# First block of a fused decoder-layer kernel: unscaled products with the norm applied to their sums, two-part loads and a new split of work between engines

## What was changed

x is loaded contiguously, from one array for each block, in two halves that alternate with two halves of the first unit's weights; the table of gains goes ahead of them on the same queue. ScalarE makes the high half of x times its gain, unscaled by the root, VectorE makes the squares and the low halves of x and of the first unit's weights, and the first unit is multiplied by halves of the contraction, with the ones matmuls of the sum of squares between and after them. The root is written to SBUF and each of block 0's eight units is multiplied by it in place in PSUM, ahead of the convolution. The gate rows of block 0 come from unscaled x and from weights that GpSimd scaled by the gain, behind unit 2. GpSimd makes the low halves of the other weights in pieces of 512 columns. The order of the steps of block 0 is new, and the table of logarithm and exponential is loaded at the start.

```diff
--- before.py
+++ after.py
@@ -93,10 +93,10 @@
 
 
     kv = lambda j, *fs: [("kv", j, f) for f in fs]
-    s = [("sq",), ("dm", 0), ("rr", 0), ("ws", 0), ("xn", 0), ("xs", 0), ("xl",), ("ba", 0), ("ws", 1)] + kv(0, 0)
-    s += [("ws", 2), ("ws", 3), ("bt", 0)] + kv(0, 1) + [("st", 2)] + kv(0, 2) + [("st", 3), ("ws", 4), ("ws", 5), ("st", 1), ("rr", 1), ("dg", 1)]
-    s += kv(0, 3) + [("ws", 6), ("dm", 1)] + kv(0, 4) + [("ws", 7), ("xn", 1), ("conv", 0, 0)] + kv(0, 5)
-    s += kv(0, 6) + [("ba", 1), ("xs", 1), ("st", 4)] + kv(0, 7) + [("bt", 1), ("st", 5), ("rr", 2), ("dg", 2)]
+    s = [("xs", 0), ("ws", 0), ("ws", 1)] + kv(0, 0) + [("dm", 0), ("rr", 0), ("ws", 2)] + kv(0, 1) + [("ws", 3), ("st", 2)] + kv(0, 2)
+    s += [("ba", 0), ("st", 3), ("ws", 4), ("ws", 5)] + kv(0, 3) + [("st", 1), ("rr", 1), ("dg", 1), ("bt", 0)] + kv(0, 4)
+    s += [("ws", 6), ("ws", 7), ("dm", 1)] + kv(0, 5) + [("xn", 1), ("conv", 0, 0)] + kv(0, 6) + [("ba", 1), ("xs", 1), ("st", 4)]
+    s += kv(0, 7) + [("bt", 1), ("st", 5), ("rr", 2), ("dg", 2)]
 
     s += kv(1, 0) + [("conv", 0, 1)] + kv(1, 1) + [("dm", 2), ("st", 6)] + kv(1, 2) + [("xn", 2), ("st", 7), ("st", 8), ("rr", 3)] + kv(1, 3)
     s += [("dg", 3), ("xs", 2)] + kv(1, 4) + [("ba", 2), ("conv", 1, 0)] + kv(1, 5) + [("dm", 3), ("bt", 2), ("xn", 3)] + kv(1, 6)
@@ -221,6 +221,7 @@
     dg = sb("dg", [P, W3])
     ss, rcol = (sb(n, [P, 12]) for n in ("ss", "rcol"))
     raws = sb("raws", [P, 1832])
+    wg, ones0 = part(raws, 1024, KT, 32), raws[:, 1280:1280 + P]
     kraw, kswap, vA = (raws[:, LAST * i:LAST * i + LAST] for i in range(3))
     zT = part(raws, 3 * LAST, 4, R)
     rawq = part(raws, 3 * LAST + 4 * R, 4, 3 + P)
@@ -288,8 +289,8 @@
     stat = lambda c: at_[:, D * (c % 3):D * (c % 3) + D]
     stat_rows = lambda c: DS if c == 8 else P
     stat_in = lambda c: (f"t{c % 3}", 16 * (c // 3) + (16 if c % 3 else 0))
-    sq0 = part(kT, 0, KT, W0)
-    pieces = [[(w_hi0[:, D * f:D * f + D], D * f)] for f in range(6)] + [[(w_hi6[:], 6 * D)], [(w_hi7a[:], 7 * D), (w_hi7b[:], 7 * D + 512)]]
+    sq0, x_raw = part(kT, 0, KT, W0), hp(2)
+    pieces = [[(w_hi0[:, o:o + D // 2], o) for o in (0, D // 2)]] + [[(w_hi0[:, D * f:D * f + D], D * f)] for f in range(1, 6)] + [[(w_hi6[:], 6 * D)], [(w_hi7a[:], 7 * D), (w_hi7b[:], 7 * D + 512)]]
     w_split = [[(hi, w_lo_[:, o:o + hi.shape[-1]], kvw_[:, o:o + hi.shape[-1]]) for hi, o in feature] for feature in pieces]
     memT = part(hpre, 0, KT, MEM)
     ckT, cv = part(hpre, 0, BH, MEM), part(hpre, 1024, 2, 512)
@@ -319,9 +320,9 @@
     sg, sgt = part(big, 2048, 2, R), part(big, 2048 + 2 * R, 2, 2, R)
     osq, orr, otm = (part(big, 4096 + 512 * i, BH, P) for i in range(3))
 
-    names = """k_in k2_in v_in wba_in x_in0 x_in0b x_in1 x_in2 x_in3 t0 t1 t2 kvw0 kvw0b kvw1 kvw2 kvw3 xh_ok xl_ok wh_ok sq_ok wl2_ok d_in c_in w0 w1 w2
+    names = """k_in k2_in v_in wba_in x_in0 x_in0b x_in2 x_in3 t0 t1 t2 kv0a kv0b kv1 kv2 kv4 kv6 xh_ok xl_ok wh0_ok wh_ok wg_ok sq_ok wl2_ok d_in c_in w0 w1 w2
         w3 w4 w5 panel gemm out0 out1 out2 init own_dve own_pool ss_ok rr_ok dg_ok n_mm xn_ok ba_mm ba_cp bt_mm
-        silu nd_ok nl_ok nr_ok gr_ok kn_mm rk_ok kn_ok par_z par_e par_l par_g par_m par_x par_ok rd_ok kk_mm vt_mm rb_mm e_rd
+        silu nd_ok nl_ok gr_ok kn_mm rk_ok kn_ok par_z par_e par_l par_g par_m par_x par_ok rd_ok kk_mm vt_mm rb_mm e_rd
         e_ok vb_ok at_ok ac_ok wz_ok wc_ok xc_ok we_ok xe_ok xe2_ok vtk_ok tail_ok qcv qsl rope_ok as_mm as_d as_m as_e as_n
         at_mm at_cp av_mm av_ok cs_n kq_mm kq_rb kq_e kq_ok qd_c qd_s qd_mm qd_r qd_ok dp_rd dp_d dp_e dp_ok dx_ok dw_ok dk_ok
         du_ok do_ok ds_ok dn_r don_ok da_m da_e da_n dt_cp dv_ok dm_m dm_e dm_n dmt_cp dmv_ok y_mm y_cp x5_mm xf_ok w_ok
@@ -375,8 +376,6 @@
 
     @block.sync
     def _(sp):
-        xw = io["xw"]
-
         def token_rows(c):
 
             if c > 3:
@@ -387,27 +386,30 @@
         def kv_weights(f0, f1, landed):
             sp.dma_start(kvw[:, f0:f1], io["kvw"][:, f0:f1]).then_inc(sem[landed], 16)
 
-        for k, half_in in ((0, "x_in0"), (4, "x_in0b")):
-            sp.dma_start(hp(0)[:, k:k + 4], xw[:, k:k + 4, 0:W0]).then_inc(sem[half_in], 16)
+        sp.dma_start(vec[:], io["vec"]).then_inc(sem["v_in"], 16)
+        for k, half_in, landed in ((0, "x_in0", "kv0a"), (4, "x_in0b", "kv0b")):
+            sp.dma_start(x_raw[:, k:k + 4], io["xw0"][:, k:k + 4]).then_inc(sem[half_in], 16)
+            sp.dma_start(kvw[:, 0, k:k + 4], io["kvw"][:, 0, k:k + 4]).then_inc(sem[landed], 16)
         sp.dma_start(kc[:, 0:K_FIRST], io["k_const"][:, 0:K_FIRST]).then_inc(sem["k_in"], 16)
-        kv_weights(0, 1, "kvw0")
+        kv_weights(1, 2, "kv1")
         sp.dma_start(wba[:], io["wba"]).then_inc(sem["wba_in"], 16)
-        kv_weights(1, 2, "kvw0b")
-        kv_weights(2, 4, "kvw1")
+        kv_weights(2, 4, "kv2")
         token_rows(2)
         token_rows(3)
-        kv_weights(4, 6, "kvw2")
+        kv_weights(4, 6, "kv4")
         token_rows(1)
-        kv_weights(6, 8, "kvw3")
-        sp.dma_start(hp(1), xw[:, :, 256:256 + W0]).then_inc(sem["x_in1"], 16)
+        kv_weights(6, 8, "kv6")
+        sp.wait_ge(sem["xh_ok"], 1)
+        sp.dma_start(hp(1), io["xw1"]).then_inc(sem["x_in0"], 16)
         token_rows(4)
         token_rows(5)
         sp.dma_start(kc[:, K_FIRST:], io["k_const"][:, K_FIRST:]).then_inc(sem["k2_in"], 16)
-        sp.dma_start(hp(2), xw[:, :, 512:512 + W0]).then_inc(sem["x_in2"], 16)
+        sp.wait_ge(sem["ba_mm"], 1)
+        sp.dma_start(hp(2), io["xw2"]).then_inc(sem["x_in2"], 16)
         token_rows(6)
         token_rows(7)
         token_rows(8)
-        sp.dma_start(hlast[:], xw[:, :, 768:768 + W3]).then_inc(sem["x_in3"], 16)
+        sp.dma_start(hlast[:], io["xw3"]).then_inc(sem["x_in3"], 16)
         token_rows(9)
         token_rows(10)
         for dst, src in ((rope, "rope"), (maskp[:], "maskp"), (maskd[:], "maskd"), (Sd[:], "s_rec"), (winkT[:, 0:WIN], "winkT"),
@@ -523,13 +525,44 @@
         def gate_rows(j):
 
             if j == 0:
-                pe.wait_ge(sem["wba_in"], 16)
-            pe.wait_ge(sem["xn_ok"], 2 * turn[j])
+
+                pe.wait_ge(sem["wg_ok"], 1)
+                claim(4, "ba_cp", 1)
+                for k in range(KT):
+                    g = k % 4
+                    mm = pe.matmul(psum[32 * g:32 * g + 32, 4, 0:2 * P], wg[:, k], x_raw[:, k, HALO:], start=(k < 4), stop=(k >= 4))
+                mm.then_inc(sem["ba_mm"], 1)
+                return
+            pe.wait_ge(sem["xn_ok"], 2 * turn[j] - 2)
             claim(4, "ba_cp", ba_turn[j])
             for k in range(KT):
                 g = k % 4
                 mm = pe.matmul(psum[32 * g:32 * g + 32, 4, 0:width(j) - HALO], wba[:, k, :], x_of(j)[:, k, HALO:], start=(k < 4), stop=(k >= 4))
             mm.then_inc(sem["ba_mm"], 1)
+
+        def first_unit():
+
+            out = psum[:, bank_of(("kv", 0, 0)), 0:W0]
+            for i in range(2):
+                ks = range(4 * i, 4 * i + 4)
+                pe.wait_ge(sem["xh_ok"], i + 1)
+                pe.wait_ge(sem["wh0_ok"], i + 1)
+                for k in ks:
+                    pe.matmul(out, w_hi[0][k], x_hi[0][:, k], start=(k == 0), stop=False)
+                pe.wait_ge(sem["xl_ok"], 2 * i + 1)
+                for k in ks:
+                    pe.matmul(out, w_hi[0][k], x_lo[0][:, k], start=False, stop=False)
+                pe.wait_ge(sem["xl_ok"], 2 * i + 2)
+                for k in ks:
+                    mm = pe.matmul(out, w_lo[:, 0, k], x_hi[0][:, k], start=False, stop=(k == KT - 1))
+                if i == 0:
+
+                    pe.wait_ge(sem["sq_ok"], 1)
+                    pe.wait_ge(sem["init"], 7)
+                    claim(6, "rr_ok", 1)
+                    for k in range(4):
+                        pe.matmul(psum[:, 6, 0:W0], ones0, sq0[:, k], start=(k == 0), stop=False)
+            mm.then_inc(sem["gemm"], 1)
 
         own = lambda k: hlast[:, k, HALO + P:]
         rows3 = lambda n, w=R: [slice(w * i, w * i + w) for i in range(n)]
@@ -537,20 +570,18 @@
             kind, *arg = step
             if kind == "dm":
                 j = arg[0]
-                pe.wait_ge(sem["k_in"], 16)
-                claim(6, "xn_ok", 2 * turn[j])
                 if j == 0:
 
-                    pe.wait_ge(sem["sq_ok"], 1)
-                    for k in range(6):
-                        if k == 4:
-                            pe.wait_ge(sem["sq_ok"], 3)
-                        mm = pe.matmul(psum[:, 6, 0:W0], ones, sq0[:, k], start=(k == 0), stop=(k == 5))
+                    pe.wait_ge(sem["sq_ok"], 2)
+                    for k in (4, 5):
+                        mm = pe.matmul(psum[:, 6, 0:W0], ones0, sq0[:, k], start=False, stop=(k == 5))
                     mm.then_inc(sem["n_mm"], 1)
                     continue
+                pe.wait_ge(sem["k_in"], 16)
+                claim(6, "xn_ok", 2 * turn[j] - 2)
```

(121 more changed lines are left out.)

## The computation

```python
def _rms_norm(x, gain):
    xf = x.astype(jnp.float32)
    y = xf * lax.rsqrt(jnp.mean(xf * xf, axis=-1, keepdims=True) + EPS)
    return (y * gain.astype(jnp.float32)).astype(x.dtype)
...
    h = _rms_norm(x, p['ln_mix_pre'])
    qa, ka, va, qkvb, bb, ab, zb, qc, gates = jnp.split(h @ p['w_in'], _split_points(), axis=-1)
...
    conv = sum(xx[:, i:i + L] * conv_w[i].astype(qkv_raw.dtype) for i in range(CONV_W))
    qkv = jax.nn.silu(conv).astype(jnp.float32)
...
    beta = jax.nn.sigmoid(b_raw.astype(jnp.float32))
    g = -jnp.exp(a_log.astype(jnp.float32)) * jax.nn.softplus(a_raw.astype(jnp.float32) + dt_bias.astype(jnp.float32))
```

## Baseline

| | |
|---|---|
| time, median of 3 | 519.53 us |
| profiled execution, time | 517.54 us |
| its slowest core, span | 515.8 us |
| spans of the eight cores | 509.4 to 515.8 us |
| TensorE matmuls busy | 477.2 us (93%) |
| VectorE, ScalarE, GpSimd busy | 242.8, 163.8, 116.1 us |
| chain that ended last | PE 76%, DVE 13%, ACT 6%, DMA 2% |
| a multiply-add of the convolution (L1375), mean | 484 ns |
| a first multiply of the convolution (L1373), mean | 479 ns |
| low half of one unit's weights on GpSimd (L1767), mean | 2410 ns |

### Its profile

One profiled execution on the slowest core, in us unless ns is written; L12 is line 12 of the kernel. 1 busy time (PEld: TensorE's weight loads), 2 busy tenths in 40 slices (PEclk: granted clock), 3 DMA queues, 4 the chain that ended last, 5 costly groups with the idle time before them and its releaser, 6 DMA issues.

```text
span 515.8 us, 9896 instructions; the slowest of 8 cores (509.4 to 515.8 us)
## 1 busy us (share of the span) xinstructions
PE 477.2 (93%) x4091; PEld 441.9 (86%) x4091; DVE 242.8 (47%) x541; ACT 163.8 (32%) x331; POOL 116.1 (23%) x156
## 2 busy tenths in 40 slices
PE   0588999999999997999899999989989999999994
PEld 0388999999999995458788999989989999999994
DVE  0277798978752996676132565623116111111002
ACT  2563953435566213426543211211022000000101
POOL 0184340556573960230000000003330000000001
PEclk9798999999999998899989999999998999999999
DMA  8973620004367672155547212237994999999981
GB/s 196 341 217 110 189 86 1 1 3 128 117 207 221 225 236 93 56 189 158 153 132 236 85 42 83 84 114 248 313 323 170 295 290 288 293 304 255 301 281 43
DMA packets 29788, 91.61 MB, mean 178 GB/s; under 512 B 3464, under 2 KB 8604, under 8 KB 29232
## 3 DMA queue, kind: packets, MB, share of 16 engines
q1 hardware_dynamic: 29600, 90.92, 56.7%
q10 hardware_dynamic: 144, 0.05, 0.1%
HBM read 88.61 MB, written 2.42 MB: 176 GB/s over the span
## 4 chain that ended last, share of the span: by engine, by line
PE 76%; DVE 13%; ACT 6%; DMA 2%; issue 2%; POOL 1%; SPq 0%; DVEq 0%; ACTq 0%
PE psum L501 41%; PE psum L582 12%; PE psum L506 7%; PE psum L636 3%; DMA kc<-in_k_const 2%; DVE tmp L1437 2%; DVE tmp L1438 2%; DVE z L1375 2%; ACT big L976 2%; DVE hpre L1348 2%; PE psum L948 1%; ACT L974 1%; POOL x_lo L370 1%; ACT z L976 1%; PE psum L855 1%
## 5 line engine op out<-in xcount | busy, mean ns | idle before, releaser
L501 PE MATMUL psum<-hlast,ring 128*128 128x132 f32 (+2 forms) x672 | 85.8, 285 | 0.0
L501 PEld LDWEIGHTS psum<-hlast,ring 128*128 128x128 f32 x672 | 81.1, 191 | 3.0 <-issue 1.3
L501 PE MATMUL psum<-vb,ring 128*128 128x132 f32 x672 | 75.9, 276 | 0.0
L501 PEld LDWEIGHTS psum<-vb,ring 128*128 128x128 f32 x672 | 75.8, 190 | 0.0
L1375 DVE SCALAR_TENSOR_TENSOR z<-psum,vec,z 128x256 f32<-128x256 f32 x96 | 46.5, 484 | 3.4
L974 ACT ACT_TABLE_LOAD x26 | 33.4, 1283 | 38.9 <-DVE z L1375 11.9
L501 PE MATMUL psum<-at,ring 128*128 128x132 f32 x352 | 39.8, 276 | 0.0
L501 PEld LDWEIGHTS psum<-at,ring 128*128 128x128 f32 x352 | 39.7, 190 | 0.0
L582 PE MATMUL psum<-x_lo,w_hi 128*128 128x260 f32 (+1 forms) x280 | 39.3, 284 | 0.4 <-POOL x_lo L370 0.3
L1717 DVE TENSOR_TENSOR big<-psum,rb 128x264 f32<-128x264 f32 x22 | 9.4, 432 | 59.2 <-PE psum L501 56.9
L582 PEld LDWEIGHTS psum<-x_lo,w_hi 128*128 128x128 f32 x280 | 36.3, 189 | 1.2 <-POOL x_lo L370 0.5
(11 more groups left out here) (370 smaller groups left out, 784.8 us busy)
## 6 DMA issues: line engine op xcount, KB each, us to landing
ring<-in_wp SPq DMA_DIRECT2D x130, 512.0 KB, 5.0
at<-in_xt SPq DMA_DIRECT2D x7, 512.0 KB, 11.4
kvw<-in_kvw SPq DMA_DIRECT2D x3, 1024.0 KB, 16.3
ring<-in_wp SPq DMA_DIRECT2D x8, 384.0 KB, 5.5
hpre<-in_xw SPq DMA_DIRECT2D x2, 1040.0 KB, 15.8
hlast<-in_xw SPq DMA_DIRECT2D x1, 1056.0 KB, 7.9
hpre<-in_xw SPq DMA_DIRECT2D x2, 520.0 KB, 8.2
kvw<-in_kvw SPq DMA_DIRECT2D x2, 512.0 KB, 11.4
```

Source lines behind the costliest of these rows:

```text
L501: mm = pe.matmul(out, ring[:, a % RING, P * b:P * b + P], rhs(k0 + i), start=(k0 + i == 0), stop=(k0 + i == last - 1))
```

## On the chip

New time over old: 0.9885, so faster.

The changed kernel takes 0.9885 of the time before (95% interval 0.9854 to 0.9917): 1.15%, or about 6 us of 519.5, less. This compares executions in which every core had a mean granted clock near 0.98 (512.85 to 514.00 us after the change, 517.54 to 519.53 before); in the others, and in nearly all of the experiments, some cores stood lower, near 0.92, and the time was some 20 us longer, so that the medians of all executions, 524.24 us after and 526.52 before, mix the two. The forecast was 510.0 us, 9.5 less, so the direction held and the size was too large.

A forecast was written before the change was run, and what follows sets the result against it. TensorE was taken as bound by what must happen before its first product; 10 to 11 us gained there, some given back, left 8 to 11, so 519.5 us became 510.0, range 504 to 516.

The forecast's parts named there:

- The first product near 7.5 us: Head of the kernel: x halves in at about 5.5 and 8 us, splits about 2 us each, first products near 7.5.
- The first unit done at 17, the sum of squares at 18.5 us: TensorE's first unit at the slow clock: done at 17 us against about 28 before, 10 to 11 us gained.
- VectorE at about 2.6 us a unit, just below TensorE's 2.9: Block 0's eight units: VectorE pays a further 0.5 us in each, about 2.6 us a unit against TensorE's 2.9.
- The scaling of block 1 near 38 us instead of 46.84: VectorE's scaling of block 1 (3.25 us), ahead of block 1's low products: begins near 38 us instead of 46.84.
- Block 1's first unit done near 49 instead of 58.5 us, 8 to 11 us left: Block 1's first unit, behind scaling, high half and GpSimd's low half in series: ends near 49 us, 8 to 11 left.
- Nothing behind it grows: Rest of the kernel behind block 1's first unit: no growth, so the 8 to 11 us left reach the end.
- VectorE and GpSimd slow each other (the rival, 531 us): Block 0: TensorE pauses for banks and root, slow clock doubles some 20 us of products; about 531 us, over 2% slower 0.04.

## Afterwards

### Why the forecast had the right direction and too large a size

The measured outcome has one cause for the gain and another for its size. The gain comes from the start: the root, the scaling and the split behind it no longer stand ahead of the first product, which begins at 9.06 us instead of 20.71 as a mean of the cores. It is only 6 us at the end because 6.1 us are given back in the next 60 to 70: from the first product to the copy of the gates into `ba` (the mark below), 65.4 us before and 71.5 after. The main part of that is the place of one step: VectorE now scales block 1 behind its work on unit 5 of block 0, and TensorE then has only unit 6 to do before the gate rows that read the scaled x; before, the step stood ahead of VectorE's unit 5 and TensorE had units 5 and 6. TensorE therefore stands 3.0 us on every core and then multiplies at a lower clock: from the start of unit 6 to the start of block 1's first unit it takes 12.0 us instead of 7.3. With that one step put ahead of unit 5 again, these units took 7.8 us, and the whole stretch from the first product to the copy 66.9, 4.6 less.

- **The first product near 7.5 us.** Measured 9.06 as a mean, 8.0 to 10.4 over the cores, so no core reached it. On the slowest core the first half of x came at 5.98 us, where 5.5 was assumed, and its high half and that of the weights took ScalarE until 8.4, 2.4 us instead of about 2; the rest is the spread of the cores, which the estimate left out. It is a small miss. The contiguous loads brought the first product forward by about 1.0 us, as the run with short rows of x showed (10.34 instead of 9.34).
- **The first unit done at 17, the sum of squares at 18.5 us.** Held, a little early: on the slowest core the last product of the unit ended at 15.7 and that of the squares at 16.5. The clock rose sooner than assumed: four products took 0.65 us from 14.5 on, beside 1.21 at 8.52. The gain of 10 to 11 us there held too: the second unit began at 16.9 us instead of 27.3 as a mean.
- **VectorE at about 2.6 us a unit, just below TensorE's 2.9.** The times hold: 0.44 for the multiplication, 0.48 and 1.52 for the convolution, 2.4 a unit. What it costs was not given a term: without the eight multiplications the stretch took 69.6 instead of 71.5 us, about 1.9 less, or 1.3 when the one core with a long wait for the diagonal is left out of the changed kernel's mean. So "too full a VectorE" is a part of the loss, not the whole: 2.4 of the 3.0 us of pause stay without them.
- **The scaling of block 1 near 38 us instead of 46.84.** Half right. The 38 holds: the mean of the cores is 38.3. But 46.84 was the slowest core, with a wait of 2.5 us in it, and was compared with a count without waits; the mean before was 44.7, and the two cores without the long wait for the diagonal scaled at 40.7 and 43.2. The lead at this point was 6.4 us and not 8.8.
- **Block 1's first unit done near 49 instead of 58.5 us, 8 to 11 us left. This is the step that failed.** As means of the cores this unit ended at 50.9 us, and at 56.4 before: 5.5 left, and 5.5 at the mark. About 2 us of the miss are the comparison with the slowest core's 58.5. The rest, again about 2, is the path: the forecast followed the scaling, the high half and GpSimd's low half in series, and the low half held TensorE up on one core only, by 0.6 us. What held it up was the gate rows, which read the scaled x earlier in TensorE's list, and TensorE's idle time there was put at nothing. Counting VectorE as nearly full should have led to the question of what TensorE has left to do while VectorE scales for 3.25 us: only unit 6. At the start of unit 6 the lead was still 9.8 us; at the start of block 1's first unit it was 5.1, so this cost 4.7, where the forecast let 0 to 3 us go. In the pause the granted clock falls; on the slowest core it was 0.69 in the window from 40 to 50 us, and gate rows and unit 7 took 6.8 us instead of the 4.15 that they take with no pause ahead of them.
- **Nothing behind it grows.** Held. The lead of 5.5 us at the mark is 5.3 us of mean span at the end. With GpSimd made to wait for the diagonal and the scaling put one unit earlier, both together, the cores of one chip with a mean clock above 0.965 had spans of 504.0 us, beside 509.0 for the changed kernel and 514.5 for the one before: removing the two pauses nearly doubles the gain.
- **VectorE and GpSimd slow each other (the rival, 531 us).** The meeting of the two happens, but it was there before the change too, and only a single core was hit hard; the rest of the rival does not: in the first 76 us none of TensorE's waits is for a bank or for the root, and the granted clock from the first product to the mark was 0.97 as a mean, 0.95 before. The operation that writes four columns of the diagonal takes 0.22 us alone and took 4.63 on the slowest core, under GpSimd's run of low halves. The pause of TensorE behind it has a mean of 1.4 us over the cores, before 1.95. As the metric is the slowest core, its spread matters: in the profiled run the core with 4.3 us of pause was the slowest, with 511.6 us, and three cores without it had 505.2 to 507.7. With GpSimd made to wait until the diagonal is written, the operations took 0.22 and 0.42 us and the stretch 69.6 us, 2.0 less. The core that reached the mark last did so at 88.3 us before, at 84.7 in the changed kernel, 79.7 with that wait of GpSimd, 78.8 with the earlier scaling and 76.8 with both. So for the slowest core the two losses weigh about the same, but a pause of 4.3 us is not in every profile: two of the changed kernel had one such core each, the one with x in short rows had none, and its last core came at 82.4.

The rows of the mechanism, GpSimd's on the slowest core of the changed kernel:

```profile
18.58 12.55 POOL L1814 TENSOR_TENSOR w_lo<-kvw,w_hi 128x512 fp32r<-128x512 f32 x10 [1.01 <-ACT w_hi L1006]
31.07 1.29 POOL L1814 TENSOR_TENSOR w_lo<-kvw,w_hi7a 128x512 fp32r<-128x512 f32 x1
32.29 1.29 POOL L1814 TENSOR_TENSOR w_lo<-kvw,w_hi7b 128x512 fp32r<-128x512 f32 x1
```

The last of them ends at 33.58 us, and the four-column operation of VectorE, begun at 28.96, ends at 33.59. On another core of the same execution it waits only for the GpSimd instruction in flight, and the operation behind it for the next one:

```profile
29.94 0.98 DVE L1375 TENSOR_SCALAR dg<-kc,rcol 128x4 f32<-128x4 f32 x1
30.84 1.56 DVE L1378 TENSOR_TENSOR dg<-kc,rcol 128x256 f32<-128x256 f32 x1
```

On the slowest core before, with pieces of 1024 columns on GpSimd, the second operation took longer:

```profile
37.19 2.64 DVE L1333 TENSOR_TENSOR dg<-kc,rcol 128x256 f32<-128x256 f32 x1
```

The usual wait is shorter with pieces of 512 columns; no run changed the pieces alone. The convolution's multiply-adds, which read PSUM and SBUF, kept to 0.5 us each beside the same GpSimd run. The Trainium skill, in the page "SBUF — State Buffer", section "Who interferes with whom", says that a VectorE instruction with two SBUF inputs contends with a GpSimd instruction that reads SBUF, that one in a 2-port mode contends with GpSimd too, and that there whoever issues first gets the shared port pair for the whole instruction; by that rule the wait would end with the GpSimd instruction in flight. The trace agrees for the waits of 0.98 and 1.56 us and on the convolution being spared, but the wait of 4.63 us went past the starts of three further GpSimd instructions of 1.25 to 1.29 us each.

The starts of TensorE's units split the 6.1 us given back, as means of the cores. From the first product to the start of unit 5 they are 1.5 us (21.8 before, 23.3 after), in unit 5 itself 0.3 and in units 6 and 7 with their gate rows 4.7; behind that 0.4 come back. In the first part the products of the sum of squares moved from ahead of the first product to behind it, where they take 3.85 us on the slowest core; how the 1.5 us fall on them, on the multiplications and on the diagonal is not settled. The two edits together take 5.4 to 6.2 us off the stretch (two profiles each); part of that is the diagonal's pause, which was there before the change.

### What to carry to other kernels

When work is taken off the head of a list that several engines follow in order, look at once for the next place where one engine's long step (here 3.25 us of scaling) has only one unit of the other's work beside it; moving it by one unit was worth 4.6 us, where the head had gained 11.65. Read such a place on every core and not only on the slowest: a count without waits must be set against the mean of the cores, and a wait that only some cores have sets the slowest core and so the metric. A pause of TensorE is paid twice, once as idle time and once in the products at a lower clock behind it.

### What the runs showed of the hardware that was not expected

A VectorE operation on 128x4 elements can stand for 4.63 us (and 4.64 in another run on another chip) behind a run of GpSimd operations on SBUF that are issued back to back, until that run ends, and not just for the one in flight. On other cores the same operation waited for one GpSimd end (0.98 us, and then 1.56 for the operation behind it), or for none (0.22) where it fell in a gap of GpSimd's run or at the very end of one of its operations. What decides between one end and the whole run is not shown: on the core with 4.63 us it began 0.36 us behind the start of the GpSimd operation in flight, on one with 0.98 us 0.37 behind.
